# The last stage of an encoder layer: six routed rows per token, a LayerNorm, and results that leave from two buffers

### What is the reference?

```python
routed = zeros((T + 1, D), f32).at[buf_tok].add(yb.reshape(P, D))[:T]   # six weighted expert rows per token
shared = (silu(xt @ w_sh_gate) * (xt @ w_sh_up)) @ w_sh_down
y = (routed + shared).astype(x.dtype)
return layer_norm(ALPHA * x + y, ln2_g, ln2_b)

def layer_norm(x, g, b):
    mu = x.mean(-1, keepdims=True)
    var = square(x - mu).mean(-1, keepdims=True)
    return (x - mu) * rsqrt(var + LN_EPS) * g + b
```

### What does the change do?

The two new result buffers are called `normal`, and lie with `squares` in the sixth weight buffer. GpSimd's additions are gone. VectorE adds rows 4 and 5 to `acc` one after the other, adds the PSUM sum with an operation that also gives the row sum, and derives the mean and its negative from that. ScalarE squares the tile with the negative mean as bias and sums the squares along the row; the division by D and the epsilon are part of its square root. The centred tile is written to `normal[i % 2]`, is finished there, and is stored from there; before tile i is centred, VectorE waits until the store of tile i-2 is complete.

```diff
--- before.py
+++ after.py
@@ -320,6 +320,8 @@
 
         land = [slabs(weights[n], TOPK) for n in range(NB - 1)]
         ln2 = weights[NB - 1][:, 0:2 * D]
+        normal = [weights[NB - 1][:, (2 + n) * D:(3 + n) * D] for n in range(2)]
+        squares = weights[NB - 1][:, 4 * D:5 * D]
         xg = [hw[:, n * D:(n + 1) * D] for n in range(2)]
         xT = [slabs(aTr[:, n * D:(n + 1) * D], KC) for n in range(2)]
         yrow = [aTr[:, 2 * D:3 * D], hw[:, 2 * D:3 * D]]
@@ -459,7 +461,7 @@
         xt_ready = sem("gathered_T_ready")
         y_stored = [sem(f"y_scattered{n}") for n in range(2)]
         s_yb = [[sem(f"routed_rows_loaded{n}_{m}") for m in range(2)] for n in range(NB - 1)]
-        half_added = sem("last_two_rows_added")
+        mean_ready = sem("row_means_ready")
         yb_used = sem("last_routed_rows_added")
         sum_filled = sem("routed_rows_summed")
         sum_taken = sem("routed_sums_taken")
@@ -620,8 +622,7 @@
             for i in range(NT):
                 if i == NB - 1:
                     sp.wait_ge(sum_filled, 1)
-                    sp.wait_ge(half_added, 1)
-                    sp.wait_ge(yb_used, 1)
+                    sp.wait_ge(yb_used, 2)
                 n = i % (NB - 1)
                 for m in range(2):
                     three = slice(3 * m, 3 * m + 3)
@@ -630,7 +631,7 @@
                 sp.wait_ge(out_ready, i + 1)
                 dst = d["y_prompt"][i * P:(i + 1) * P, :] if i < NTP else \
                     d["y_sample"][(i - NTP) * P:(i - NTP + 1) * P, :]
-                sp.dma_start(dst, acc[:, i, :]).then_inc(out_stored, 16)
+                sp.dma_start(dst, normal[i % 2]).then_inc(out_stored, 16)
             sp.wait_ge(out_stored, 16 * NT)
 
 
@@ -1304,8 +1305,11 @@
                 sc.wait_ge(gu_filled, r + (NR + 1))
                 fn(xT[ODD], slabs(pg[:, :], KC), ACT.Copy).then_inc(xt_ready, 1)
             for i in range(NT):
+                sc.wait_ge(mean_ready, i + 1)
+                fn(squares, acc[:, i, :], ACT.Square, bias=mv[:, 2 * i + 1:2 * i + 2],
+                   accum_out=std[:, i:i + 1]).then_inc(var_ready, 1)
                 sc.wait_ge(var_ready, 2 * NT + 3 + i)
-                fn(std[:, i:i + 1], std[:, i:i + 1], ACT.Sqrt).then_inc(std_ready, 1)
+                fn(std[:, i:i + 1], std[:, i:i + 1], ACT.Sqrt, scale=1.0 / D, bias=bst[:, 0:1]).then_inc(std_ready, 1)
 
 
         @block.vector
@@ -1743,24 +1747,34 @@
                 ve.wait_ge(ht_filled, r + NR)
                 v.tensor_tensor(hid[ODD], silu_g[ODD], gu[ODD][:, F:2 * F], ALU.mult).then_inc(h_ready, 1)
 
+            link(v.memset(bst[:, 0:1], LN_EPS))
+
             def summed(i):
-                ve.wait_ge(half_added, i + 1)
-                v.tensor_tensor(acc[:, i, :], acc[:, i, :], land[i % (NB - 1)][:, TOPK - 2, :], ALU.add).then_inc(yb_used, 1)
-                ve.wait_ge(yb_used, i + 1)
+                n = i % (NB - 1)
+                ve.wait_ge(s_yb[n][1], 16 * (i // (NB - 1) + 1))
+                for m in range(2):
+                    v.tensor_tensor(acc[:, i, :], acc[:, i, :], land[n][:, TOPK - 2 + m, :], ALU.add).then_inc(yb_used, 1)
+                    ve.wait_ge(yb_used, 2 * i + m + 1)
                 ve.wait_ge(sum_filled, i + 1)
-                v.tensor_tensor(acc[:, i, :], acc[:, i, :], pairY[i % 2][:, :], ALU.add).then_inc(sum_taken, 1)
+                v.scalar_tensor_tensor(out=acc[:, i, :], in0=acc[:, i, :], scalar=1.0, in1=pairY[i % 2][:, :],
+                                       op0=ALU.mult, op1=ALU.add, accum_out=mv[:, 2 * i:2 * i + 1]).then_inc(sum_taken, 1)
                 ve.wait_ge(sum_taken, i + 1)
-                statistics(acc[:, i, :], i, D)
-                v.tensor_scalar(std[:, i:i + 1], mv[:, 2 * i + 1:2 * i + 2], LN_EPS, None, ALU.add).then_inc(var_ready, 1)
+                link(v.tensor_scalar(mv[:, 2 * i + 1:2 * i + 2], mv[:, 2 * i:2 * i + 1], -1.0 / D, None, ALU.mult))
+                v.tensor_scalar(mv[:, 2 * i:2 * i + 1], mv[:, 2 * i:2 * i + 1], 1.0 / D, None, ALU.mult).then_inc(mean_ready, 1)
+                ve.wait_ge(mean_ready, i + 1)
                 if i == 0:
                     ve.wait_ge(s_ln2, 32)
-                centred(acc[:, i, :], i, ln2[:, 0:D])
+                if i >= 2:
+                    ve.wait_ge(out_stored, 16 * (i - 1))
+                link(v.scalar_tensor_tensor(out=normal[i % 2], in0=acc[:, i, :], scalar=mv[:, 2 * i:2 * i + 1], in1=ln2[:, 0:D],
+                                            op0=ALU.subtract, op1=ALU.mult))
 
             def finished(i):
                 asked[0] += 1
                 ve.wait_ge(std_ready, asked[0])
                 link(v.reciprocal(rstd[:, i:i + 1], std[:, i:i + 1]))
-                normalised(acc[:, i, :], i, ln2[:, D:2 * D]).then_inc(out_ready, 1)
+                v.scalar_tensor_tensor(out=normal[i % 2], in0=normal[i % 2], scalar=rstd[:, i:i + 1], in1=ln2[:, D:2 * D],
+                                       op0=ALU.mult, op1=ALU.add).then_inc(out_ready, 1)
 
             summed(0)
             for i in range(1, NT):
@@ -1819,12 +1833,6 @@
                 g.indirect_dma_start(d["y_dram"], bass.IndirectOffsetOnAxis(dstcol, 0), yrow[ODD], None,
                                      bounds_check=T * KSTRIDE - 1, oob_is_err=False).then_inc(y_stored[ODD], 16)
                 chain.restart()
-
-            for i in range(NT):
-                n = i % (NB - 1)
-                po.wait_ge(s_yb[n][1], 16 * (i // (NB - 1) + 1))
-                g.tensor_tensor(land[n][:, TOPK - 2, :], land[n][:, TOPK - 2, :], land[n][:, TOPK - 1, :],
-                                ALU.add).then_inc(half_added, 1)
 
 
 _INS = ("x_prompt", "x_sample", "ln_in_g", "ln_in_b", "w_in", "a_ln_g", "a_ln_b", "a_ws", "a_sb",
```

### What does the profiler show before the change?

The page is one execution under the profiler, slowest core; times in us unless marked ns, Lnnn a source line. Parts: engine busy times, 40 slices in busy tenths (PEclk is TensorE's granted clock), DMA queues, the critical chain, the costliest instruction groups (busy, mean ns, idle before and its releaser), DMA issues.

```text
span 1898.6 us, 18081 instructions
## 1 busy us (share of the span) xinstructions
PE 1816.5 (96%) x6817; PEld 954.7 (50%) x6817; DVE 655.2 (35%) x1008; ACT 322.4 (17%) x471; POOL 148.0 (8%) x159
## 2 busy tenths in 40 slices
PE   6999999999999999999999987999999999999976
PEld 3444456666666565556555544344444444444422
DVE  5011038888898863001115685000000000000019
ACT  1111121111111111111001210222222222222210
POOL 0000000000000000000000004111111111111112
PEclk9999999999999999999999999999999999999988
DMA  5115011110111001111162008999999999999547
GB/s 215 45 44 191 8 33 34 34 33 22 33 33 33 1 21 46 55 33 56 50 223 87 34 1 325 367 413 390 385 381 363 398 353 376 389 379 360 212 195 316
DMA packets 124958, 330.67 MB, mean 174 GB/s; under 512 B 11840, under 2 KB 68192, under 8 KB 106720
## 3 DMA queue, kind: packets, MB, share of 16 engines
q1 hardware_dynamic: 109200, 292.06, 40.9%
q0 software_dynamic: 15696, 37.77, 5.0%
HBM read 311.44 MB, written 37.75 MB: 184 GB/s over the span
## 4 chain that ended last, share of the span: by engine, by line
PE 87%; DVE 9%; DMA 1%; issue 1%; ACT 1%; DVEq 0%; SPq 0%; POOLq 0%; POOL 0%; ACTq 0%
PE pA L1020 19%; PE pg L667 10%; PE pB L1046 10%; PE pg L694 9%; PE pg L817 9%; PE pB L848 4%; PE pg L1007 3%; PE pB L895 2%; PE pA L895 2%; PE pA L840 2%; PE pg L707 2%; PE pB L750 2%; PE pX L908 1%; PE pA L787 1%; PE pA L750 1%
## 5 line engine op out<-in xcount | busy, mean ns | idle before, releaser
L694 PE MATMUL pg<-rA,hw 128*128 128x384 f32 x768 | 259.6, 486 | 0.7 <-ACT aTr L1154 0.7
L1735 DVE TENSOR_TENSOR rows<-rows,pA 128x256 f32<-128x256 f32 x53 | 22.3, 421 | 603.8 <-ACT rows L1266 603.8
L667 PE MATMUL pg<-rEF,rA 128*128 128x512 f32 x448 | 195.3, 598 | 3.1 <-ACT rCD L1133 3.1
L694 PEld LDWEIGHTS pg<-rA,hw 128*128 128x128 f32 x768 | 140.6, 190 | 84.1 <-ACT aTr L1154 0.9
L817 PE MATMUL pg<-rA,hw 128*128 128x384 f32 x512 | 165.3, 486 | 0.0
L1020 PE MATMUL pA<-rCD,aTr 128*64 128x512 f32 (+1 forms) x416 | 155.4, 594 | 0.0
L667 PEld LDWEIGHTS pg<-rEF,rA 128*128 128x128 f32 x448 | 85.8, 192 | 109.9 <-issue 109.9
L817 PEld LDWEIGHTS pg<-rA,hw 128*128 128x128 f32 x512 | 97.2, 190 | 67.6
L1020 PE MATMUL pA<-ew,aTr 128*64 128x512 f32 (+1 forms) x256 | 113.9, 598 | 0.0
L1020 PE MATMUL pA<-rEF,aTr 128*64 128x512 f32 (+1 forms) x256 | 113.2, 595 | 0.0
L1020 PE MATMUL pA<-rA,aTr 128*64 128x512 f32 (+1 forms) x240 | 106.8, 598 | 0.0
(11 more groups left out here) (304 smaller groups left out, 2387.3 us busy)
## 6 DMA issues: line engine op xcount, KB each, us to landing
rCD<-w_e_gate SPq DMA_DIRECT2D x22, 1024.0 KB, 8.7
rCD<-w_e_up SPq DMA_DIRECT2D x22, 1024.0 KB, 11.9
rCD<-w_e_down SPq DMA_DIRECT2D x22, 1024.0 KB, 12.8
hw<-w_in SPq DMA_DIRECT2D x40, 512.0 KB, 4.0
rA<-w_e_gate SPq DMA_DIRECT2D x11, 1024.0 KB, 5.4
rA<-w_e_up SPq DMA_DIRECT2D x11, 1024.0 KB, 7.5
rA<-w_e_down SPq DMA_DIRECT2D x11, 1024.0 KB, 12.5
ew<-w_e_gate SPq DMA_DIRECT2D x11, 1024.0 KB, 7.6
```

The costliest lines, as they stand in the source:

```text
L667: last = mm(big_bank(fill), x1T[:, c, i * P:(i + 1) * P], strip[n % 2][:, c, :], start=(c == 0), stop=(c == KC - 1))
L694: last = mm(pg[:, n * 512:n * 512 + HALF], hw3[m][:, c, :], x1T[:, c, n * HALF:(n + 1) * HALF], start=(c == 0), stop=(c == KC - 1))
```

### How long did it take before?

| | us |
|---|---|
| Time, median of 3 runs (lowest, highest) | 1903.97 (1901.08, 1904.21) |
| The profiled execution, its own time | 1900.44 |
| Span of the profiled execution | 1898.6 |
| TensorE busy over the span | 1816.5 |
| VectorE busy | 655.2 |
| ScalarE busy | 322.4 |
| GpSimd busy | 148.0 |
| Loads of routed rows issued | 1833 to 1849 |
| VectorE's first operation of the last stage | 1845.29 |

### Faster or slower?

The edit cost 0.63% of the run time.

The kernel after takes 1915.88 us (median of 4 runs, 1915.76 to 1916.20), the kernel before 1904.09 us (median of 4 runs, 1901.08 to 1906.15): slower, ratio 1.0063, 95% interval 1.0046 to 1.0081. The span of the profiled execution is 1913.8 us.

A forecast was written before the change was run, and what follows sets the result against it. VectorE, in order, sets the end: held until tile 0's store lands at 1879.5, then 2.8, 21.0, 1.5 and 3.1 give 1907.9 against a span of 1898.6, about 9 us more. Predicted 1913 us, range 1905 to 1918.

The forecast's parts named there:

- Without the wait, some 5 us of gain: Last stage: without GpSimd's additions four tiles go from 8.25 us each to 7.0, so the end comes some 5 us earlier.
- an even trade: VectorE's work per tile: statistics traded for a second addition and two one-column operations, staying at an estimated 7.0 us.
- The prediction's 2.81 us: VectorE's centring before the change: 2.81 us while GpSimd adds, 1.27 us without; the change removes that collision.
- Tile 0's store issued at about 1860: Last stage: tile 0's result store, issued at 1862.67 before, is issued at about 1860 after the change.
- That store lands near 1879.5: Tile 0's store lands near 1879.5; VectorE, able to centre tile 2 at 1864 or 1865, stands about 15 us.
- The sum behind the release, 28.4 us for the rest: From 1879.5: tile 2's centring and tile 1's finish 2.8, three tiles 21.0, last finish 1.5, last store 3.1 us.
- The later tiles do not wait again: After tile 2 the buffer pair costs nothing: stores land in 2.6 us, some 4.3 us of sums precede each centring.
- The way to the other side, a landing of tile 0's store within 5 us: Strongest counter-case: store 0 lands within some 5 us, the wait nearly vanishes, about 1899 us; within 0.2% had chance 0.10.

### Why was the prediction right, and what in it was mis-sized?

**The main cause.** The kernel became slower, 1904.1 to 1915.9 us, because VectorE may not centre tile 2 before tile 0's result has left the first of two buffers. That store stands in SyncE's queue behind loads issued before it. VectorE stood still for 19.07 us. With six result buffers, a place of its own for each tile, and everything else as changed, the kernel took 1896.2 us beside a kernel before of 1902.5; with the two buffers and their wait alone put into the kernel before, it took 1915.7. In the time of the last stage alone, counted from its first load, the wait cost 17.2 us (77.9 against 60.6) and the rest of the change gave back 4.9 (65.5 against 60.6), which leaves the measured loss of 12.4.

**Without the wait, some 5 us of gain: the size came out, in part by luck.** The prediction said that GpSimd's additions stretch VectorE's centring, that taking them away frees that, four times 1.26 us, and that a tile stays at 7.0 us of VectorE's own work. A tile took 6.87 us in the kernel after, each centring 1.28, and no VectorE operation waited for ScalarE's square. With six buffers the stage was 4.9 us shorter than before, and the medians 6.4 us apart. But of these 4.9 us only 3.6 lie between the centrings of tiles 1 and 5, where the prediction had its 5.0; 1.6 us of VectorE's time went into waiting for loads there. Another 1.4 us came from a place that the prediction held to be an even trade: with the statistics gone, tile 1's centring begins 1.65 us after the start of its last sum and not 3.03, and the added second addition falls into VectorE's wait for TensorE.

How GpSimd and VectorE collide is plain in the traces. Before, one GpSimd addition ended at 1857.70 + 2.34 = 1860.04, and the centring that had begun beside it at 1858.32 ended at 1861.13, 1.09 us later. In the kernel with the two buffers alone, another ended at 1885.21 and the centring beside it at 1886.29, 1.08 us later. How long such a centring takes depends on how early it begins. The prediction's 2.81 us is one of five in the kernel before, of 2.28, 2.81, 1.69, 3.03 and 2.63 us, and each ends 1.07 to 1.09 us after its GpSimd addition. The shortest and its addition:

```profile
1865.11 2.35 POOL L1826 TENSOR_TENSOR rCD<-rCD 128x1024 f32<-128x1024 f32 x1 [5.06 <-DMA rCD<-y_dram]
...
1866.84 1.69 DVE L1333 SCALAR_TENSOR_TENSOR rEF<-rEF,mv,rB 128x1024 f32<-128x1024 f32 x1
```

Beside GpSimd the centring hardly moves, then it runs for nearly its normal time of 1.27 us. The Trainium skill (SBUF — State Buffer, "SBUF: two separate sides") describes a port pair for which VectorE, in an operation with two SBUF inputs, and a GpSimd operation that reads SBUF exclude each other: whichever starts first holds it for the whole instruction and the other is fully blocked. These rows agree. No run took GpSimd's additions away alone, so what they cost is read from the traces and not isolated.

**Tile 0's store issued at about 1860: right.** It was issued at 1862.86 in an execution whose stage began 2.8 us later. VectorE was ready to centre tile 2 at 1866.9, with the 2.8 us taken off 1864.0, and the prediction had 1864 or 1865.

**That store lands near 1879.5: mis-sized, the one term that was clearly off.** The prediction carried the 19.2 us of the store before over to an issue 2.7 us earlier. It took 23.0 us and landed at 1885.85, 3.5 us too late even with the stage's later start taken off, so that VectorE stood for 19.1 us and not for about 15. The 19.2 us were not the store's own time but what was left of the queue. In the stage's own time, from its first load, tile 0's store was issued at 29.5 us before and landed at 48.8; issued at 26.9 in the kernel after it landed at 49.9, and issued at 26.7 with six buffers at 48.7. The last load landed at 49.0, 48.7 and 49.0 in these three, within 1.2 us of the store. So an earlier issue gained nothing, and that is 2.4 of the 3.5 us.

The other 1.1 us stay open. Where VectorE stood and waited for tile 0's store, with two buffers, with three, and with the two buffers alone, it landed at 49.8 to 49.9 us of the stage; in the two kernels that did not wait, at 48.7 and 48.8. In the kernel after, the 16 DMA engines were busy to only 6%, about the share of one, in the last 2.65 us before the landing, so a few late pieces decided the moment. Why they were later where VectorE stood still, no run shows.

**The sum behind the release, 28.4 us for the rest: right.** Measured from the release to the end of the span were 1913.80 - 1885.94 = 27.9. Of the 12.4 us that the stage lost, the prediction had 9.3. The missing 3.1 are the late release of 3.6, which is the late landing and 0.1 us from there to the centring, less these 0.5. The predicted 1913 us lay 2.9 below the measured 1915.9.

**The later tiles do not wait again: right.** Their stores landed in 2.6 us, and no centring after tile 2's has idle time before it.

**The way to the other side, a landing of tile 0's store within 5 us: not even a queue of its own gives that.** With the stores issued by ScalarE the landing fell from 23.0 to 9.25 us and the wait from 19.1 to twice 5.4, and the kernel took 1906.6 us. Most of the delay was therefore the place in the queue (13.7 us), and the 6.7 us over the idle 2.6 are put down to engines that the loads kept full.

### What carries over to other kernels?

In these runs a wait for a store cost nothing where the queues were empty, 5.4 us beside loads on another queue, and 11 to 19 us behind loads in its own. Before giving results fewer buffers than there are tiles, look for the landing time of the stores that nobody waits for yet, and read it as a moment, when the loads ahead are done, not as a duration that moves with the issue. Where an engine works in order, the price is the stall with all later tiles behind it; rows that the engine has just consumed are a free place for the result, if nothing is loaded over them.

### What did the runs show of the hardware that was not expected?

- On its own queue, a store of 512 KB took 9.25 and 9.38 us beside saturated loads, 2.6 us without. While the first was under way its queue moved 0.52 MB of 3.84, 14%, and the loads' queue the rest.
- Stores issued 6.9 us apart behind the same loads landed 1.3 us apart (1882.2, 1883.5, 1884.8).
- Kernels whose code ahead of the last stage is the same reached it up to 3.4 us apart (first load at 1833.1, 1833.5, 1834.3, 1836.0 and 1836.5 in the kernels compared here), so that a change of a few us in a stage is better read from the stage's own first load than from the span.
- In the kernel after, the DMA engines' share was only 6% in the last 2.65 us before the first store landed, about that of one engine of sixteen: the store counted as landed only at the end of it.
